# Activation table sets of a two-layer hybrid decoder loaded by explicit instructions, each placed at the head of the step that needs it

**Trace summary.** How to read it: one execution, slowest core, us unless ns; L and a number is a source line. 1 busy time by engine, 2 the same in 40 slices (tenths; PEclk the granted TensorE clock), 3 DMA queues, 4 the chain that set the end, 5 groups by cost and what they waited for, 6 DMA issues and landing times.

```text
span 1268.3 us, 19094 instructions; the slowest of 8 cores (1251.4 to 1268.3 us)
## 1 busy us (share of the span) xinstructions
PE 884.8 (70%) x6700; PEld 432.8 (34%) x6700; DVE 753.1 (59%) x1411; ACT 491.0 (39%) x730; POOL 115.1 (9%) x162
## 2 busy tenths in 40 slices
PE   0358965877777795549696976777788696727782
PEld 0124533443434531214243533344344442203331
DVE  0354469757777338564644576657787518485554
ACT  0431342434445563512442241433545365422432
POOL 2000000043200000000010000016120001000000
PEclk9879878988988687859898887888898698767787
DMA  9923163200012676371393263200010594351313
GB/s 178 252 73 114 52 132 34 37 7 1 2 18 35 110 109 200 128 171 67 133 253 98 67 150 34 34 4 7 1 18 2 102 103 137 111 166 67 130 70 135
DMA packets 85693, 112.23 MB, mean 88 GB/s; under 512 B 10016, under 2 KB 55264, under 8 KB 84576
## 3 DMA queue, kind: packets, MB, share of 16 engines
q1 hardware_dynamic: 55344, 72.77, 19.4%
q0 software_dynamic: 30256, 38.24, 18.2%
HBM read 105.55 MB, written 26.91 MB: 104 GB/s over the span
## 4 chain that ended last, share of the span: by engine, by line
PE 40%; DVE 25%; issue 14%; ACT 9%; DMA 8%; SPq 2%; DVEq 1%; POOL 0%; ACTq 0%; POOLq 0%
PE ps L674 15%; PE ps L1025 8%; DMA s_mix<-ck 5%; DVE s_F L1483 4%; PE ps L680 4%; DVE s_F L1850 3%; DVE s_wch L1483 3%; PE ps L699 2%; DVE s_hnT L1491 2%; PE ps L889 2%; DVE s_F L1890 2%; SPq L2225 2%; PE ps L692 1%; ACT L1182 1%; DVE s_xb L1483 1%
## 5 line engine op out<-in xcount | busy, mean ns | idle before, releaser
L674 PE MATMUL ps<-s_hnT,s_wch 128*128 128x512 bf16 x1536 | 401.1, 419 | 39.3 <-ACT s_qb L1182 23.0
L674 PEld LDWEIGHTS ps<-s_hnT,s_wch 128*128 128x128 bf16 x1536 | 154.6, 105 | 250.5 <-issue 116.8
L1182 ACT ACT_TABLE_LOAD x80 | 102.6, 1283 | 146.2 <-PE ps L674 69.8
L1025 PE MATMUL ps<-s_mix,s_wch 128*128 128x512 bf16 x512 | 128.2, 414 | 16.0 <-DVE s_mix L1483 11.9
L1182 ACT ACTIVATE s_F<-ps 128x512 f32<-128x512 f32 (+2 forms) x100 | 62.5, 676 | 116.3 <-PE ps L979 63.4
L680 PE MATMUL ps<-s_wch,s_hnT 128*128 128x260 bf16 (+1 forms) x512 | 73.8, 302 | 28.6 <-DVE s_wch L1483 15.1
L1025 PEld LDWEIGHTS ps<-s_mix,s_wch 128*128 128x128 bf16 x512 | 53.1, 105 | 87.2 <-issue 37.4
L1483 DVE TENSOR_TENSOR s_F<-ps,s_F 128x512 f32<-128x512 f32 x80 | 51.1, 685 | 52.8 <-PE ps L674 30.6
L1850 DVE TENSOR_TENSOR s_F<-s_mix,s_F 128x1024 f32<-128x1024 f32 x32 | 39.0, 1219 | 49.0 <-DMA s_mix<-ck 44.3
L680 PEld LDWEIGHTS ps<-s_wch,s_hnT 128*128 128x128 bf16 x512 | 52.6, 107 | 43.4 <-issue 30.1
L1483 DVE TENSOR_TENSOR s_ET<-ps,s_kf 128x512 bf16<-128x512 f32 x64 | 41.1, 684 | 30.0 <-PE ps L795 28.4
(11 more groups left out here) (308 smaller groups left out, 1400.5 us busy)
## 6 DMA issues: line engine op xcount, KB each, us to landing
s_wch<-w_in POOLq DMA_DIRECT2D x12, 1024.0 KB, 10.5
s_F<-c_rope SPq DMA_DIRECT2D x8, 1024.0 KB, 6.0
s_mix<-ck POOLq DMA_DIRECT2D x16, 512.0 KB, 5.7
s_mix<-cv POOLq DMA_DIRECT2D x16, 512.0 KB, 5.4
s_hnT<-xT SPq DMA_DIRECT2D x2, 2048.0 KB, 13.1
s_xb<-xT SPq DMA_DIRECT2D x2, 2048.0 KB, 18.1
s_F<-xT SPq DMA_DIRECT2D x2, 2048.0 KB, 21.6
s_mix<-xT SPq DMA_DIRECT2D x2, 2048.0 KB, 23.7
```

What stands on the lines that cost most here:

```text
L674: ins = e.matmul(ps[:, :], lhsT=wb[:, kt, c0:c0 + 128], rhs=hnT[:, kt, ts(b)], start=(kt == 0), stop=(kt == 7))
L1025: ins = e.matmul(ps[:, :], lhsT=wo[:, kt, cc(dt_ % 4)], rhs=mix[:, kt, ts(b)], start=(kt == 0), stop=(kt == 7))
L1182: e.activation(out=out, in_=in_, func=func, **kw).then_inc(*R.emptied(key))
```

**Old kernel.**

| | before |
|---|---|
| time, median of 3 runs (all) | 1266.56 us (1266.43, 1266.56, 1268.73) |
| profiled execution, span of its slowest core (core 1) | 1268.3 us |
| spans of the 8 cores | 1251.4 to 1268.3 us |
| mean granted TensorE clock, both dies | 0.843, 0.845 of full speed |
| TensorE matmul busy | 884.8 us (70%) |
| VectorE busy | 753.1 us (59%) |
| ScalarE busy | 491.0 us (39%), of it 102.6 us in 80 table loads at one source line |
| chain that ended last | TensorE 40%, VectorE 25%, issue 14%, ScalarE 9%, DMA 8% |

**Task.**

```python
hn = _rms_norm(x, norm_w)                       # x * rsqrt(mean(x^2) + eps) * w
proj = jnp.einsum('btd,de->bte', hn, w_in)
(r_q, r_k, r_v, r_g, m_q, m_k, m_v, m_o, m_g, m_i, m_f,
 s_u, s_g, a_q, a_g) = jnp.split(proj, SPLIT_IDX, axis=-1)
ro, ret_new = _retention(rq, rk, heads(r_v, RET_HEADS), ret_s)
ret_out = _head_norm(ro, ret_gn) * jax.nn.silu(r_g)
lf = jax.nn.log_sigmoid(m_f + ml_b_f)
mh, c_new, n_new, m_new = _mlstm(...)
ml_out = _head_norm(mh * jax.nn.sigmoid(heads(m_o, ML_HEADS)), ml_gn) * jax.nn.silu(m_g)
sy, s5r_new, s5i_new = _s5(...)                 # exp, sin and cos of the step sizes
sy = jax.nn.gelu(sy)
sy = sy * jax.nn.sigmoid(jnp.einsum('btc,ce->bte', sy, s5_w_glu))
s5_out = sy * jax.nn.silu(s_g)
xa = _mem_attend(heads(a_q, XA_HEADS), mem_k, mem_v)   # softmax
xa_out = xa * jax.nn.silu(a_g)
mix = jnp.concatenate([ret_out, ml_out, s5_out, xa_out], axis=-1)
y = x + jnp.einsum('bte,ed->btd', mix, w_out)
```

**Change tried.** An explicit load of the table set is issued by ScalarE whenever the last set loaded is another one, at the head of the step (or, inside `evac`, ahead of its wait), instead of directly before the activation. The kernel's own table of homes says which set serves which function; ln and exp share one. The first set is loaded ahead of the wait for the constants. Activations, waits and their order stay as they are.

```diff
--- before.py
+++ after.py
@@ -191,6 +191,10 @@
     rope = np.stack([t.reshape(128, T) for t in tabs], axis=1).astype(np.float32)
     return kf, kb, rope
 
+
+LNEXP = "natural_log_exp_and_others"
+TABLES = {AF.Exp: LNEXP, AF.Ln: LNEXP, AF.Sigmoid: "sigmoid_and_others", AF.Silu: "silu_and_others", AF.Sin: "silu_and_others",
+          AF.Gelu_apprx_tanh: "gelu_apprx_tanh_and_others"}
 
 NSLOT = 5
 SW = 520
@@ -1177,7 +1181,16 @@
 
     def scalar_program(e):
 
+        loaded = []
+
+        def table(func):
+            home = TABLES.get(func)
+            if home is not None and loaded[-1:] != [home]:
+                loaded.append(home)
+                e.preload_act_table_set(home)
+
         def evac(key, out, in_, func=AF.Copy, **kw):
+            table(func)
             e.wait_ge(*R.full(key))
             e.activation(out=out, in_=in_, func=func, **kw).then_inc(*R.emptied(key))
 
@@ -1192,6 +1205,7 @@
             e.activation(out=squares(b), in_=xb[b], func=AF.Square).then_inc(*S.sq.up(l, b))
 
         def norm_b(l, b):
+            table(AF.Ln)
             key = ("nrm", l, b)
             if b > 0:
                 e.wait_ge(*S.hn.at(l, b - 1))
@@ -1219,6 +1234,7 @@
             evac(key, vr[b % 2][:, c], bk(key)[:, 0:260].rearrange("p (h e) -> p h e", h=4))
 
         def p_gate(l, g, b, i):
+            table(AF.Silu)
             if i == 0:
                 if g == 0 and b >= 2:
                     e.wait_ge(*R.empty(("num", l, 0, b - 2, 1)))
@@ -1232,6 +1248,7 @@
             evac(key, gt[b % 2][:, i, :], bk(key)[:, :], AF.Silu)
 
         def p_mf(l, g, b):
+            table(AF.Exp)
             if b == 0:
                 e.wait_ge(*S.roped.at(l, NBLK - 1, 1))
             elif b == 1:
@@ -1257,6 +1275,7 @@
 
         def p_mo(l, g, b, i):
             key = ("mo", l, b, i)
+            table(AF.Sigmoid)
             if i == 0 and b >= 2:
                 e.wait_ge(*R.empty(("num", l, 1, b - 2, 1)))
             elif i == 0 and b == 0:
@@ -1418,12 +1447,15 @@
                 evac(key, u1[ft].rearrange("p (s j) -> p s j", s=8)[:, :, b * 64:(b + 1) * 64], bk(key)[:, :].rearrange("p (j s) -> p s j", s=8))
 
         def s5d(l):
+            table(AF.Exp)
             e.activation(out=sA[:, 0, :], in_=s5par[:, l, 2, :], func=AF.Exp).then_inc(*S.s5a.up(l, 0))
 
         def s5t(l):
             ang, sn, mag = T1[:, 0:392], T2[:, 540:932], T2[:, 400:536]
+            table(AF.Exp)
             e.wait_ge(*S.s5v.at(l))
             e.activation(out=mag, in_=mag, func=AF.Exp).then_inc(*A.up())
+            table(AF.Sin)
             e.activation(out=sn, in_=ang, func=AF.Sin).then_inc(*A.up())
             e.wait_ge(*A.now())
             e.activation(out=ang, in_=ang, func=AF.Abs).then_inc(*A.up())
```

**After the run.** New time over old: 0.9839, so faster.

The changed kernel takes 1249.36 us (median of 4 runs, 1245.66 to 1250.05), the kernel before 1266.61 us (median of 4): 17.2 us less. The ratio is 0.9839, 95% interval 0.9812 to 0.9865, which is 20 us (17 to 24). A run here and there in this study was disturbed on one die; the ratios leave such runs out.

A forecast was written before the change was run, and what follows sets the result against it. No single engine was taken to bound the kernel; the chain changes hands (TensorE 40%, VectorE 25%, ScalarE 9%). Of about 26 us reachable, a little under half, about 12 us, gave 1255 us, range 1245 to 1264 us (8 in 10).

The forecast's parts named there:

- moves loads out of the stretch behind a wait into the idle time ahead of it: ScalarE's table loads: none taken away; only loads on the chain with idle time before them count; faster by over 0.2%: 0.84.
- about 35 loads on the chain: Chain followed through both layers: about 35 table loads lie on it, 18 in the first layer.
- second paths: A VectorE step, matmul group or next weight or cache transfer shortly behind the chain takes over when a load is hidden.
- The bound: Loads on the chain with idle time before them: at most 23 x 1.28 = 29 us, about 26 after a cut.
- The discount: Of about 26 us a little under half is taken, about 12 us or 0.9%, for second paths and the clock.
- about 12 loads stand directly behind other ScalarE work and stay: Of the about 35 loads on the chain, about 12 have other ScalarE work directly ahead and are not hidden.
- The strongest way to the slower side: Loads hold back evacuations TensorE or VectorE waits for, or clock pays back denser matmuls: near 1271 us; slower by over 0.2%: 0.05.
- TensorE's granted clock may fall a little as its pauses shrink: TensorE's matmuls: granted clock, 0.84 on the mean, may fall a little with shorter pauses; no separate size given.

**Why the prediction was right, and where its sizes were off.**

**The direction and the cause.** It said that the change removes no load and moves loads out of the stretch behind a wait into the idle time ahead of it. Shown: 101 loads of 1283 ns in both kernels, ScalarE's idle time before the 80 at the evacuation line 146.2 us, and 2.8 us before all 101 afterwards. Shown as the cause: with the same written loads put back directly before their activations, behind the waits, the kernel took 1274.4 us beside 1276.2 us of the kernel before on that chip, ratio 0.9989 (0.9951 to 1.0026), so that 0.1% and at most 0.5% of the 1.6% was left. The place of the loads makes the gain. It comes from both halves of the program: with the loads ahead of the waits only in the gate and variance steps of the retention and mLSTM blocks the kernel gained 15 us (8 to 23), with them ahead only everywhere else 13 us (4 to 22).

**The count of loads on the chain.** It counted about 35 loads on the chain, 45 us at 1.28 us. A kernel without changes of table set, with copies in place of silu, sigmoid, gelu and sin, took 40 us less than the kernel before (ratio 0.9687, 33 to 47 us). The two agree, but in part by luck: in that kernel the same matmuls were also busy for 16 us less (the table below), which the count did not hold. How much of those 40 us is the loads' own time, and how much second paths took from it, stays open.

**The term that was mis-sized.** It held at most 26 us to be reachable and took a little under half, 12 us, because second paths would take over and the clock would fall. The bound itself was slightly high: of the loads on the chain with idle time before them, four in each layer have less than 1.28 us (0.14, 0.93, 0.96 and 0.17 us in the first), and what they lack comes to 6 us, so 24 us. Measured were 17.2 us by the medians and 20 us (17 to 24) by the ratio, two thirds and more of the bound. The discount was too large: the clock, counted in it as a loss, moved the other way, and of the 24 loads on the chain after none has more than 0.02 us of idle time before it. It was not wrong in kind: a gate's load that stood behind its wait until 393.5 us was hidden whole and gave 0.39 us, the time that TensorE had waited for that gate; in the output stage the hidden load gave its full 1.3 us, as the full bank, the gate, the norm and the next matmuls follow one another there with no other work.

**The loads that stay.** It said that about 12 loads stand directly behind other ScalarE work and stay, 15 us. Between the changed kernel and the one without changes of set lie 19 us (12 to 27). The chain after, the work that ended last followed back, holds 24 loads, twice as many: 12 at full length, three close together around the S5 discretisation in each layer among them, and 12 in part, 22 us in all. One in each output stage is new there: the load is now at the head of the sample norm's step, ahead of squares that need none, and TensorE waits for those squares. The strongest way to the slower side, a step's load that holds back something TensorE waits for, did occur, but at two places with 1.28 us each.

**The clock.** It said that TensorE's granted clock may fall a little as its pauses shrink. That step was wrong in sign. The table has the mean over the eight cores of each profile, and the busy time of the same 6700 matmuls on cores 1, 5 and 7 (mean of the three):

| kernel | granted clock | matmuls busy, us |
|---|---|---|
| each load twice, behind the waits | 0.823 | 906 |
| each load twice, ahead of the waits | 0.836 | 890 |
| before | 0.844 | 879 |
| written loads put back behind the waits | 0.846 | 876 |
| changed | 0.853 | 871 |
| no changes of set | 0.852 | 864 |

The kernels with longer pauses had the lower clock and the longer matmuls, and between the last two rows the clock no longer rises. Most of each mean is time at 1.0 (2.4 GHz) and 0.5 (1.2 GHz): on core 1 the time at 0.5 fell from 414 us before to 371 us in the changed kernel. The fear was not empty, though: cores 2 and 3 of the changed kernel spent some 130 us at 0.81, which no core did in the profile before, and core 3 was the slowest of the eight. Whether that level has to do with the change is not shown; it stands also on cores 4 and 5 where the loads were ahead only outside those block steps, and on no core where each load was written twice. The Trainium skill, page "TensorE: Matmul & The Clock Gate", Part 1, says that the throttled rate is the default state and that activity releases it; by that rule the clock falls as pauses are added and rises as they are taken away, the direction of these means; by the opposite one the kernel with doubled loads would have had the highest. The matmuls of the changed kernel were 6 to 9 us shorter than in the two kernels with single loads behind the waits; how much of that lay on the chain, and so how much of the 17 us came this way, was not separated.

**What to carry to other kernels.**

Look at the idle time in front of each table load. Where it is 1.28 us or more and what the load holds up is what the next engine waits for, issue the load before the wait; where ScalarE comes straight from other work, moving the load gains nothing, and fewer changes of set are what is left. Price each hidden load by how long the next engine waited for that activation (0.39 us at one gate, 1.3 us in the output stage), and put the load behind those activations of the step that need no table, not at the step's head (this follows from the two loads ahead of squares that came onto the chain; no run placed them otherwise). To learn what is left, a run with every function replaced by one that needs no load gives the whole cost of the sets, with what the shorter pauses do to the matmuls in it.

**What the runs showed of the hardware.**

A change of set cost 1.29 to 1.30 us and no more: the activation behind a load started 1.30 us after the load in the output stage (618.92 to 620.22) and 1.29 us in a block stage (353.71 to 355.00), and two loads in a row stood 1.29 us apart. In the kernel before, where every load stands directly before its activation, the step from load to activation is 1.29 to 1.30 us for all 101 loads on all eight cores. The Trainium skill, page "ScalarE: Activation LUTs", "What ACT_TABLE_LOAD costs", gives 1283 ns for the load, which the rows show to the nanosecond, and a drain of about 1380 ns with it, 2.66 us for every switch. These rows hold no such drain between the end of the work ahead and the start of the load, nor behind it; here the measurement decides.

A load to the set already held took as long as one to another set: the second of each pair, 1283 ns on the mean.

A microsecond added to ScalarE cost more than a microsecond removed gave: 101 loads added behind the waits cost 94 us, and taking away 100 of the 101 that were there gave 40 us.

The granted clock has a third value in these traces: 0.81, on two neighbouring cores at a time (cores 2 and 3 of the changed kernel between 100 and 260 us), while the other cores of the same die had 0.95 from 226 to 258 us.
